# Two attentions rebuilt, norm sums moved, and a multiplication given to GpSimd in a four-layer float32 kernel

**Trace summary.** One profiled execution on the slowest core, in us unless ns is written; L12 is line 12 of the kernel. 1 busy time (PEld: TensorE's weight loads), 2 busy tenths in 40 slices (PEclk: granted clock), 3 DMA queues, 4 the chain that ended last, 5 costly groups with the idle time before them and its releaser, 6 DMA issues.

```text
span 1919.6 us, 32302 instructions
## 1 busy us (share of the span) xinstructions
PE 1834.1 (96%) x12988; PEld 1698.5 (88%) x12988; DVE 1430.7 (75%) x2273; ACT 995.7 (52%) x1549; POOL 18.5 (1%) x22
## 2 busy tenths in 40 slices
PE   7789999975999999999998989999999999989999
PEld 7569999975999998899997669889988999688899
DVE  5737888767788878888975877888788846756654
ACT  5436554553555355535564854554455445555552
POOL 3000000000000000000000000000000000000000
PEclk9769999987999999999998989999999999999999
DMA  8304558541454857785543006778667744124452
GB/s 334 109 29 158 187 178 325 180 151 56 144 188 182 332 204 286 280 330 211 178 175 130 1 2 262 277 289 310 262 249 285 271 170 159 39 88 176 177 195 89
DMA packets 62157, 367.20 MB, mean 191 GB/s; under 512 B 6912, under 2 KB 7040, under 8 KB 27360
## 3 DMA queue, kind: packets, MB, share of 16 engines
q1 hardware_dynamic: 61488, 362.69, 51.6%
q0 software_dynamic: 560, 3.01, 0.4%
HBM read 364.63 MB, written 1.05 MB: 190 GB/s over the span
## 4 chain that ended last, share of the span: by engine, by line
PE 90%; DVE 7%; ACT 2%; issue 1%; DMA 1%; SPq 0%; DVEq 0%; ACTq 0%
PE psum L322 17%; PE psum L324 16%; PE psum L323 16%; PE psum L375 16%; PE psum L377 8%; PE psum L360 2%; PE psum L713 2%; PE psum L500 1%; DVE lo L1348 1%; PE psum L487 1%; PE psum L519 1%; PE psum L664 1%; PE psum L367 1%; PE psum L531 1%; PE psum L543 1%; DVE S L1634 1%
## 5 line engine op out<-in xcount | busy, mean ns | idle before, releaser
L1348 DVE TENSOR_TENSOR lo<-raw,hi 128x1024 fp32r<-128x1024 f32 x542 | 642.0, 1225 | 245.5 <-ACT hi L915 245.4
L915 ACT ACTIVATE hi<-raw 128x1024 fp32r<-128x1024 f32 x542 | 543.3, 1051 | 473.6 <-PE psum L324 440.8
L375 PE MATMUL psum<-XHL,hi 128*128 128x512 f32 x1344 | 473.1, 398 | 0.8 <-DVE lo L1348 0.8
L322 PE MATMUL psum<-XHL,hi 128*128 128x256 f32 x1440 | 410.9, 285 | 0.8 <-DVE lo L1348 0.8
L324 PE MATMUL psum<-XHL,lo 128*128 128x256 f32 x1440 | 407.5, 283 | 0.0
L323 PE MATMUL psum<-XHL,hi 128*128 128x256 f32 x1440 | 407.5, 283 | 0.0
L322 PE MATMUL psum<-HH,hi 128*128 (+1 forms) x1328 | 380.1, 286 | 6.0 <-DVE lo L1348 6.0
L323 PE MATMUL psum<-HL,hi 128*128 (+1 forms) x1328 | 378.1, 285 | 0.0
L324 PE MATMUL psum<-HH,lo 128*128 (+1 forms) x1328 | 377.8, 284 | 0.0
L377 PE MATMUL psum<-XHL,lo 128*128 128x256 f32 x1344 | 376.2, 280 | 0.0
L375 PEld LDWEIGHTS psum<-XHL,hi 128*128 128x128 f32 x1344 | 252.4, 188 | 63.1 <-DVE lo L1348 1.3
(11 more groups left out here) (286 smaller groups left out, 1833.4 us busy)
## 6 DMA issues: line engine op xcount, KB each, us to landing
raw<-slabs_dram SPq DMA_DIRECT2D x270, 1024.0 KB, 4.8
modw<-wmod_dram SPq DMA_DIRECT2D x144, 512.0 KB, 5.7
A<-small_dram POOLq DMA_DIRECT2D x1, 1536.0 KB, 12.0
X<-x_dram SPq DMA_DIRECT2D x4, 256.0 KB, 3.6
raw<-slabs_dram SPq DMA_DIRECT2D x2, 512.0 KB, 6.9
out_dram<-X SPq DMA_DIRECT2D x4, 256.0 KB, 2.4
cond<-cvec_dram POOLq DMA_DIRECT2D x1, 512.0 KB, 7.4
A<-tab_dram POOLq DMA_DIRECT2D x1, 512.0 KB, 15.8
```

The lines of the kernel that those rows point to most:

```text
L322: mm(dst, wh, xh, start=start, stop=False, skip_group_check=True)
L375: mm(dst, hi[:, k, j * P:(j + 1) * P], XHL[:, kt, :, :].rearrange("p a t -> p (a t)"), start=start, stop=False, skip_group_check=True)
L915: f(hi[:, n % SPLIT, at], raw[:, n % RAW, at], ACT.Copy).then_inc(q["hi_ready"], 1)
L1348: v.tensor_tensor(lo[:, n % SPLIT, at], raw[:, n % RAW, at], hi[:, n % SPLIT, at].bitcast(F32), ALU.subtract).then_inc(q["lo_ready"], 1)
```

**Starting point.**

| | before |
|---|---|
| median of three executions | 1920.33 us |
| profiled execution, its own time | 1921.48 us |
| its span | 1919.6 us |
| TensorE matmuls busy | 1834.1 us (96%) |
| VectorE busy | 1430.7 us (75%) |
| ScalarE busy | 995.7 us (52%) |
| GpSimd busy | 18.5 us (1%) |
| mean granted TensorE clock | 0.96 |
| chain that ended last, by engine | TensorE 90%, VectorE 7%, ScalarE 2% |

**Reference program.**

```python
def rms_norm(x, g):
    return x * rsqrt(mean(x * x, -1) + EPS) * g

# first attention: 8 heads of 64, causal with a slope per head (one block of 256 keys)
z = h @ w_in                              # 1024 x 2048
u, q, k, v = split(z, [512, 1024, 1536])
qn, kn = head_rms(q, q_gain), head_rms(k, k_gain)
logits = qn @ kn.T * 64 ** -0.5 - slope[h] * distance     # masked above the diagonal
a = softmax(logits) @ v
p = pool_w @ (moving means of u - u) * pool_scale          # 4 groups of 128
x = x + concat([p, a]) @ w_out

# latent attention: 16 heads, q and k of 96 (64 plain, 32 rotary), v of 64
q, k = rms_norm(q, q_head_g), rms_norm(k, k_head_g)        # then the rotation
o = softmax(q @ k.T * 96 ** -0.5) @ v
x = x + gate * (o @ w_out)
```

**Modification.**

1. In the first attention's input projection the order of slabs is q, k, pooled part, v. Squares of q and k are summed by head into 16 rows instead of into all partitions, and root and reciprocal are taken on the 16 rows; TensorE spreads the factors. The values come from TensorE with tokens on partitions (v weights as the moving operand), so their eight transposes go.
2. Both attentions have deeper rotation: four score banks in the first, three in the latent one, four buffers of exponentials in both. Pairs of heads are written to the rounded operand of the output projection at once, and the rest is taken straight from PSUM. The pooled part's matmuls move into the first attention, and that output projection reads the attention's first two pairs before the pooled tiles.
3. In the latent attention GpSimd multiplies by the reciprocal sums; VectorE takes only the reciprocals. The key factors are spread as two rounded float32 parts, the values are scaled by ScalarE, and the splits of the output weights move to later heads.
4. In the norms after a stage whose products accumulate over slabs (all but the two attention outputs), the first fold of squares is taken before the third pair's residual, and the sums of two folded tiles are placed before the last product of the stage. A norm has 15 unread matmuls (3, 8 and 4) instead of 16 (8 and 8); after an attention output the two groups are 8 and 4.

The diff, cut to its core:

```diff
+                        if m == KD - 1 and kk and stage != "g11_down":
+                            first_sums(bank[3])
...
+                if norms[0] == 0 or bank_of_sums == 6:
+                    first_sums(sums)
+                else:
+                    busy(3, b)
-                sums = bank[bank_of_sums]
-                pe.wait_ge(q["squares_folded"], k + 1)
-                for m in (0, 1, 4, 5, 6, 7):
-                    if m >= 4:
-                        pe.wait_ge(q["squares_ready"], 8 * k + m + 1)
-                    for j in range(2):
-                        last = mm(sums[:, j:j + 1], S[:, m * T + j * P:m * T + (j + 1) * P], ones[:, 0:1],
-                                  start=(m == 0 and j == 0), stop=False, skip_group_check=True)
+                for m in range(4, 8):
+                    pe.wait_ge(q["squares_ready"], 8 * k + m + 1)
+                    last = tile_sums(sums, m)
...
                 if k:
-                    busy(8)
+                    busy(8, b)
                 pe.wait_ge(q["diag_ready"], k + 1)
                 mm(bank[4][:, 0:T], ones, R[:, 0:T], start=True, stop=True).then_inc(q["spread_ready"], 1)
                 if k:
-                    busy(8)
-            def attention(done, heads, query, key, value, pairs, before=None):
+                    busy(4, b)
+            def attention(done, heads, query, key, value, banks, freed, preps, before, ready):
+                depth = len(banks)
                 def scores(h):
-                    if h >= 2:
-                        pe.wait_ge(q["exp_ready"], done + h - 1)
+                    ready(h)
+                    if h >= depth:
+                        pe.wait_ge(q[freed], done + h - depth + 1)
                     for j in range(2):
-                        last = mm(bank[h % 2][:, j * T:(j + 1) * T], query(h, j), key(h),
+                        last = mm(bank[banks[h % depth]][:, j * T:(j + 1) * T], query(h, j), key(h),
...
-                scores(0)
-                scores(1)
+                for h in range(depth):
+                    scores(h)
                 for h in range(heads):
-                    if before is not None:
-                        before(h)
-                    if h + 2 < heads:
-                        scores(h + 2)
+                    before(h)
+                    if h + depth < heads:
+                        scores(h + depth)
...
             def qk_sum(s):
-                if s == 2:
+                if s == 0:
                     pe.wait_ge(q["con_loaded"], 16)
-                pe.wait_ge(q["qk_squares"], s - 1)
-                mm(bank[2 + s][:, :], con_mat("pair64"), S[:, (s - 2) * 512:(s - 1) * 512],
-                   start=True, stop=True).then_inc(q["qk_sum"], 1)
-            up_stage("pa_in", 1, lambda s: qk_sum(s - 1) if 3 <= s <= 6 else None)
-            pe.wait_ge(q["even_evacuated"], 4)
-            pe.wait_ge(q["odd_evacuated"], 4)
-            for j in range(2):
-                for v in range(4):
-                    last = nc.tensor.transpose(bank[2 + j][:, v * P:(v + 1) * P],
-                                               VRAW[:, v, j * P:(j + 1) * P], ident)
-            last.then_inc(q["v_turned"], 1)
-            pe.wait_ge(q["vt_ready"], 1)
+                pe.wait_ge(q["qk_kept"], s + 1)
+                for i in (2 * s, 2 * s + 1):
+                    last = mm(bank[6][0:16, 0:T], CN[:, CON["heads"] + 14 - 2 * i:CON["heads"] + 30 - 2 * i],
+                              S[:, i * T:(i + 1) * T], start=(i == 0), stop=(i == 7), skip_group_check=True)
+                if s == 3:
+                    last.then_inc(q["qk_sum"], 1)
+            def qk_spread(s):
+                pe.wait_ge(q["qk_factor"], 1)
+                if s >= 2:
+                    pe.wait_ge(q["qk_ready"], s - 1)
+                for t in range(2):
+                    for r in range(2):
+                        at = 4 * s + 2 * t + r
+                        last = mm(bank[6 + s % 2][r * 64:r * 64 + 64, t * T:(t + 1) * T],
+                                  ident[0:16, at:at + 1].to_broadcast([16, 64]), QKF, start=(t == 0), stop=(t == 1),
+                                  skip_group_check=True)
+                last.then_inc(q["qk_spread"], 1)
+            first_up_slab("pa_in", 1)
+            for s in range(1, 6):
+                up_slab("pa_in", s)
+                if s <= 4:
+                    qk_sum(s - 1)
+            for n in (6, 7):
+                for i in range(4):
+                    if i % 2 == 0:
+                        pe.wait_ge(q["lo_ready"], 2 * n + i // 2 + 1)
+                    kt = 4 * (n - 6) + i
+                    for j in range(2):
+                        xh, xl = XH[:, kt, j * P:(j + 1) * P], XL[:, kt, j * P:(j + 1) * P]
+                        wh, wl = (w[:, n % SPLIT, i * 512:(i + 1) * 512] for w in (hi, lo))
+                        mm(bank[4 + j][:, :], xh, wh, start=(kt == 0), stop=False, skip_group_check=True)
+                        mm(bank[4 + j][:, :], xh, wl, start=False, stop=False, skip_group_check=True)
+                        last = mm(bank[4 + j][:, :], xl, wh, start=False, stop=(kt == 7), skip_group_check=True)
+                    if n == 7 and i < 2:
+                        qk_spread(2 + i)
+                last.then_inc(q["slab_used"], 1)
+                if n == 6:
+                    qk_spread(0)
+                    qk_spread(1)
+            def pool_mix(h):
+                if h == 2:
+                    pe.wait_ge(*up_count("pa_in", 6))
+                    pe.wait_ge(*up_count("pa_in", 7))
+                if h == 6:
+                    pe.wait_ge(q["pooled"], 1)
+                    pe.wait_ge(q["late_loaded"], 16 * 4)
+                    for g in range(4):
+                        last = mm(bank[6 + g // 2][:, g % 2 * T:(g % 2 + 1) * T], SW[:, g, :],
+                                  UP[:, 0, g, PAD:PAD + T], start=(g % 2 == 0), stop=(g % 2 == 1),
+                                  skip_group_check=True)
+                    last.then_inc(q["pool_mixed"], 1)
             attention(0, HEADS1,
                       lambda h, j: A1[h % 2 * 64:h % 2 * 64 + 64, h // 2, j * P:(j + 1) * P],
                       lambda h: A1[h % 2 * 64:h % 2 * 64 + 64, 4 + h // 2, :],
-                      lambda h, k: VT1[:, k, h * HD1:(h + 1) * HD1], 0)
-            pe.wait_ge(q["pooled"], 1)
-            pe.wait_ge(q["late_loaded"], 16 * 4)
-            for g in range(4):
-                last = mm(bank[6 + g // 2][:, g % 2 * T:(g % 2 + 1) * T], SW[:, g, :],
-                          UP[:, 0, g, PAD:PAD + T], start=(g % 2 == 0), stop=(g % 2 == 1),
-                          skip_group_check=True)
-            last.then_inc(q["pool_mixed"], 1)
+                      lambda h, k: VT1[:, k, h * HD1:(h + 1) * HD1], (6, 7, 0, 1), "shift_ready", 2, pool_mix,
+                      lambda h: pe.wait_ge(q["qk_ready"], 4))
...
-                    pe.wait_ge(q["mk_ready"], 2 * k - 2)
+                    pe.wait_ge(q["mk_ready"], 2 * k)
+                b = bank[7 if k else 2]
                 for t in range(2):
                     h = 4 * (k // 2) + k % 2 + 2 * t
-                    last = mm(bank[6 + k % 2][:, t * T:(t + 1) * T],
-                              CN[0:16, CON["ident"] + h:CON["ident"] + h + 1].to_broadcast([16, P]), KVAR,
-                              start=(t == 0), stop=(t == 1), skip_group_check=True)
+                    for part in range(2):
+                        last = mm(b[:, t * T:(t + 1) * T], identr[0:16, h:h + 1].to_broadcast([16, P]),
+                                  KSPLIT[0:16, part, :], start=(t == 0 and part == 0), stop=False,
+                                  skip_group_check=True)
                 last.then_inc(q["mk_spread"], 1)
...
+                if h == 2:
+                    pe.wait_ge(q["mv_kept"], 4)
+                pe.wait_ge(q["mk_ready"], 4 * (h // 4) + (4 if h % 2 else 2))
+            def next_spread(h):
+                if h in (0, 3, 4, 7, 8):
+                    mk_spread({0: 3, 3: 4, 4: 5, 7: 6, 8: 7}[h])
             attention(HEADS1, MLA_H,
                       lambda h, j: QH[:, h, j * P:(j + 1) * P],
                       lambda h: KH[:, h, :],
-                      lambda h, k: VT2[:, k, h * 64:(h + 1) * 64], HEADS1 // 2, next_keys)
+                      lambda h, k: VT2[:, k, h * 64:(h + 1) * 64], (0, 1, 6), "exp_ready", 12,
+                      next_spread, key_ready)
...
                 def keep_pair(p):
                     act.wait_ge(q["head_ready"], done + 2 * p + 2)
-                    f(cat(p), bank[4 + p % 2][:, 0:T], ACT.Copy).then_inc(q["head_kept"], 1)
-                exps(0)
+                    f(XH[:, first + p, :], bank[4 + p % 2][:, 0:T], ACT.Copy).then_inc(q["cat_hi"], 1)
+                for h in range(depth - 1):
+                    exps(h)
                 for h in range(heads):
-                    if h + 1 < heads:
```

(177 more changed lines are left out.)

150 lines of the change are left out of this document (74 added, 76 removed).

**Predicted.** TensorE was taken to set the time over the whole program, but not around the attentions. First attention, latent attention and norms gave 1920 - 22 - 11 - 3 = 1884 us, with a range of 1866 to 1904.

**Effect.** Run time stayed within half a per cent, down by 0.44%.

The kernel with the change takes 1911.37 us (median of 8 executions, 1906.70 to 1913.88), the kernel before, timed beside it, 1918.36 us (8 executions, 1913.59 to 1921.04). The ratio is 0.9956 with a 95% interval of 0.9943 to 0.9968: about 8 us faster, where 36 were forecast and 1866 us was the low, 1904 us the high end of the range.

A forecast was written before the change was run, and what follows sets the result against it.

The forecast's parts named there:

- Latent attention: Latent attention: cheaper key spreads, deeper buffers, values on ScalarE and a shorter tail give 11 us of the 60 there.
- GpSimd's 1.9 us a head: Latent attention: two GpSimd operations a head take 1.9 us, just under TensorE's pace.
- GpSimd's price: Latent attention: GpSimd's multiplication priced at 952 ns, as for a two-operand operation of 256 columns.
- Deeper buffers, value scaling on ScalarE, cheaper key spreads: Latent attention: together with a shorter tail these should give 11 us of the 60 there.
- First attention: First attention: scores about 4 us earlier, then 26.6 us instead of 43.7 to the output projection; counted as 22 us less.
- the head's step: First attention: about 2.7 us a head of VectorE work and waits, from 10.5 us busy over some five heads.
- start and tail: First attention: about 5 us beside the eight heads' work, within the 26.6 us from scores to output projection.
- Norms: Seven norms: eight of 24 one-column passes move forward; 0.4 us less each, 3 us together.
- the delay of the third pair: Norms: the earlier fold delays the third pair, allowed for in the 0.4 us counted for each norm.
- The way to a slower kernel: Latent attention: GpSimd's multiplication costs some 3 us, so sixteen heads take 96 us instead of 45; kernel about 1946 us.

**Why the prediction was right and wrong.**

The direction was right: 1911.37 against 1918.36 us, ratio 0.9956 (0.9943 to 0.9968). The size was not: 1884 us with 1904 at most was forecast, a gain of 36 us where some 8 came. The main cause, the largest single one, is the multiplication given to GpSimd. With that one piece back on VectorE and all else of the change kept, the kernel took 1902.68 us, ratio 0.9911 (0.9888 to 0.9934), some 9 us less. In its trace the stretch of the latent attention, from the last sum of key squares to the output projection's first products, was 57.2 us instead of 66.8. The rest of what is missing lies in three terms that were sized too large.

**Latent attention: forecast 11 us less, traced 6.4 us more.** This is the step that failed, and 17 of the 28 missing microseconds: 9.6 through GpSimd, 7.8 through the rest of the rebuilding. The times agree: with the latent attention as it was before and the rest of the change kept, the kernel took 1905.06 us, some 6 us less than with it, though the intervals of the two just touch. The forecast set GpSimd's 1.9 us a head beside TensorE's pace and concluded that GpSimd would keep up, as if engines only had to have room. But a head passes from one engine to the next, and the price of a link counts whole where the links form a loop. VectorE took 0.63 us for the two multiplications, GpSimd 1.84 us. In VectorE's order a head's reciprocal comes behind the maximum of the head two further on, which needs scores that TensorE issues only behind the transposes of an earlier head, which need GpSimd. The loop took 5.7 to 6.7 us for two heads, and a head's step, from its transposes to the next head's, went from 2.39 to 3.09 us while no engine was full: TensorE 16.0 of 20 us, VectorE 12.3, GpSimd 11.1. Three runs show it. GpSimd's multiplication alone, on the kernel before, made it slower: 1932.95 us, ratio 1.0070 (1.0047 to 1.0094). VectorE multiplying brought the step to 2.54 us. The reciprocal taken ahead of the maxima, with GpSimd still multiplying, gave a step of 2.80 us and 1906.16 us, ratio 0.9930 (0.9907 to 0.9954).

The time of that last kernel is clear neither of the whole change's nor of the time with VectorE multiplying, but its trace parts GpSimd's price in two. Over the first ten steps the whole change took 29.4 us, the reciprocal first 25.1 and VectorE's multiplication 25.0, so there the order is the whole price. Over the last five, between which the output weights are split, they took 17.0, 16.9 and 13.1 us: the order gave nothing back. Two multiplications there ran into VectorE's splits and took 1.82 us each instead of 0.92, which is 1.8 of the 4.0 us; the rest is not separated.

**GpSimd's price: forecast 952 ns an operation, measured 977, and the agreement is luck.** Both are means of two prices. The 952 ns came from four two-operand operations of the kernel before, of which three took 725 to 738 ns and one, begun during a split on VectorE, 1620. The 977 ns are thirty multiplications of 912 to 927 ns and two of 1817. The forecast had no term for GpSimd's work meeting VectorE's.

The Trainium skill, GPSIMD Engine Reference, section 4.1 (Engine selection), calls a one-input operation on GpSimd "roughly line-rate", and section 8 (Key points) says of elementwise work that VectorE is about twice as fast. Here the one-input multiplication of 128 by 256 float32 took 922 ns in the median on GpSimd and 350 ns on VectorE, 2.6 times as long; the measurement decides, and it is nearer to the second sentence than to the first.

**Deeper buffers, value scaling on ScalarE, cheaper key spreads: counted as most of those 11 us, worth 3.2.** Without GpSimd's part the stretch fell from 60.4 to 57.2 us: 4.2 us ahead of the first transposes and 1.2 us behind the last were gained, 2.3 us between them lost. VectorE was then 17.6 of 20 us busy and stood on the chain with key scaling, maxima, multiplications and low parts in a row. It had been 17.4 of 20 us busy before, beside TensorE's 19.7, and the deeper buffers took nothing off its work.

**First attention: forecast 22 us less, traced 18.** The kernel with the first attention and the norms changed and the latent attention as before took 1905.06 us, ratio 0.9926 (0.9908 to 0.9944), 14 us less, where these two terms had been put at 25. The mechanism held: the scores began at 73.07 instead of 81.19 us, the output projection at 106.77 instead of 124.90, and the granted clock between 90 and 110 us was 0.79 instead of 0.50. Five traces have this first attention; in them the projection began at 105.3 to 109.0 us and that clock was 0.65 to 0.86, so 18 us is one reading of 16 to 20. From the first scores to the projection 26.6 us were forecast and 33.7 measured. Two terms were mis-sized: the head's step, forecast at 2.7 us and measured at 3.26 (81.16 to 104.00 over seven steps; 3.90 before), which is 4.5 us over eight heads, and start and tail, forecast at 5 us and measured at 7.6. A start 8.1 us earlier, where 4 were forecast, made up for part of it. The forecast had added 0.6 us of waits to VectorE's busy 2.1 us a head; the chain was bias addition, maximum, multiplication and transposes in turn, 3.6 us, since the order on VectorE kept one loop a head.

**Norms: forecast 3 us less, none measured.** The norm changes alone, on the kernel before, gave 1918.61 us, ratio 1.0008 (0.9992 to 1.0024), an interval that leaves out 3 us. Of the 24 one-column passes that sum a norm's squares, eight moved ahead of a stage's last product, where they take 0.95 us of the same engine. They left the norm and entered the stage. The forecast saw the delay of the third pair, not that nothing is hidden when the engine that does the work is the one that is waited for.

**The way to a slower kernel** was put as GpSimd taking 3 us an operation. It took 0.98 in the mean, and even that price made the latent attention slower. The 45 us that it set for sixteen heads before are 38 by the traced step of 2.39. The condition was wrong: not throughput but the length of the loop decided.

What stays open: with GpSimd's multiplication alone the time rose by some 13 us, the latent stretch by 7.6; the kernel with only the first attention and the norms changed took 14 us less where the trace has 18 in the first attention; and whether the new places of the weight splits cost anything. In the kernel in which VectorE multiplies, putting them back gave 1900.15 us, ratio 0.9887 (0.9855 to 0.9919), against 0.9911; with GpSimd multiplying, where the splits and the multiplications meet, no run moved them.

**What to carry to other kernels.**

Before work goes to an engine with free time, follow one item round its loop: if that work lies between two steps which wait for each other, its latency on the new engine counts, however idle the engine is. Read that latency from single instructions, not from a mean, and look at what the neighbouring engines do during the long ones. Write down each engine's program order beside the buffers: a buffer more does nothing while an in-order engine places the later item's wait ahead of the earlier item's work. And work moved ahead of the end of a stage gained nothing here, as the engine that does it there is the one that is waited for.

**What the runs showed of the hardware.**

GpSimd's multiplication of 128 by 256 float32 by one value a partition took 912 to 927 ns in 30 of 32 cases, and its two-operand operations of 256 columns 719 to 741 ns in six of eight. Dropping one input made it no cheaper.

Such operations took longer where GpSimd began them while VectorE was splitting weights (128 by 1024, two float32 inputs from SBUF): 1817 ns twice among the multiplications, 1595 and 1592 ns among the two-operand operations, and 2869 ns for one multiplication that met two splits in a row, in the kernel before with GpSimd's multiplication alone. The two of 1817 ns began when some 1.0 us of the split was left, and took 0.9 us more than the others. A split that began during a GpSimd operation was held up in its turn: 1372, 1750 and 1802 ns against 1214 to 1227 for those that met none. VectorE's key scaling and maxima, which read PSUM, ran beside the multiplications without any such mark (912 to 927 ns). So in these traces the two engines get in each other's way in some pairs of operations and not in others, and the mean of a group hides it. The same holds of the four operations of the kernel before whose mean is 952 ns (shortest, median and longest):

```profile
L2007 POOL TENSOR_TENSOR UP<-UP x4: 725/732/1620, 42.7 to 49.1; 128x256 f32<-128x256 f32 x4
```

The granted clock did not follow TensorE's busy time. In the latent attention it stayed at 1.00 while TensorE was busy 16.0 of 20 us. In the next 20 us it fell to 0.89 with 11.4 us busy, and to 0.74 with 13.8 us busy in the kernel with the reciprocal first. In the first attention, between 90 and 110 us, TensorE was busy 16.5 of 20 us in each of five kernels with the same instructions there, and the clock was 0.65, 0.67, 0.79, 0.80 and 0.86. Busy time, which the slower clock itself lengthens, does not order the clocks.
